# Expert weights split across the expert boundary, and gathered tokens copied out 512 wide

## The edit

1. The first four units of the next expert are split at the end of the pass before, two of them ahead of the last activation's high and low parts and two behind the gathered tokens. For the first item they are split in the router stage: ScalarE does all four ahead of the softmax's exponential, VectorE two ahead of the router's steps, one while the first gather runs, and one behind it. Four small loads (64 columns wide) stand in for the units that the last pass splits and nobody uses.
2. The norm's gain is multiplied into the normalised tokens once, by VectorE, ahead of the router's steps. For that GpSimd makes eight diagonal matrices of the gain and TensorE multiplies them by ones, which leaves the gain in all partitions of two PSUM banks; these are cleared after that (before, they were cleared ahead of the norm).
3. With that, the gathered tokens are copied out in two pieces of 512 columns on either engine.

```diff
+AHEAD = 4
@@ sync, behind the experts' loads
+            for n in range(AHEAD):
+                i = PRE + NE * E_UNITS + n
+                sp.wait_ge(s_lo, extras * E_UNITS + (i - RING + 1))
+                sp.dma_start(unit(i)[:, 0:64], mstream[n, :, 0:64]).then_inc(s_w[i % RING], 16)
@@ gpsimd, last
+            pool.wait_ge(s_c, 32)
+            pool.wait_ge(s_rj, rnum["o", 7] + 1)
+            nc.gpsimd.tensor_tensor(gdiag, ident.unsqueeze(1).to_broadcast([P, KT, P]),
+                                    par[:, V_NF1 * KT:(V_NF1 + 1) * KT].unsqueeze(2).to_broadcast([P, KT, P]),
+                                    ALU.mult).then_inc(s_gd4, 1)
@@ scalar
             norm_gain(3, V_NF1, uT3)
+            a.wait_ge(s_pu, PRE)
+            for i in range(PRE, PRE + AHEAD):
+                a.wait_ge(s_w[i % RING], 16 * (i // RING + 1))
+                act_f(pair(i)[0], unit(i), ACT.Copy).then_inc(s_hi, 1)
             a.wait_ge(s_dt, 1)
             act_f(rw(48, 2), rw(44, 2), ACT.Exp).then_inc(s_de, 1)
...
                 for g in range(2):
                     a.wait_ge(s_xg, before + g + 1)
-                    for q in range(4):
-                        k = 4 * g + q
-                        ins = act_f(xeTh[:, k, :], ps[:, 2 + g, q * P:(q + 1) * P], ACT.Copy, scale=vec(V_NF1, k))
-                    ins.then_inc(s_xh, 1)
+                    act_f(xeTh[:, 4 * g:4 * g + 4, :], ps[:, 2 + g, :].rearrange("p (k s) -> p k s", k=4),
+                          ACT.Copy).then_inc(s_xh, 1)
...
-                split_e(0, 4)
                 store_output(e)
-                split_e(4, M_PAIRS)
+                split_e(AHEAD, M_PAIRS)
...
+                split_e(E_UNITS, E_UNITS + 2)
                 act_high(FJ - 1)
                 gathered_high(e * 2 + 2)
+                split_e(E_UNITS + 2, E_UNITS + AHEAD)
@@ vector
-            V.memset(ps[:, 4:6, :], 0.0)
             V.memset(ohT, 0.0)
             norm_scale(3, xn_)
             norm_gain(3, V_NF1, uT3)
+            v.wait_ge(s_gn, 1)
+            link(V.tensor_tensor(xn_, xn_, ps[:, 4:6, :].rearrange("p b n -> p (b n)").unsqueeze(1).to_broadcast(
+                [P, TT, D]), ALU.mult))
+            V.memset(ps[:, 4:6, :], 0.0)
+            for i in range(PRE, PRE + AHEAD - 2):
+                split(i)
             v.wait_ge(s_lg, 1)
...
                     v.wait_ge(s_xh, before + g + 1)
-                    for q in range(4):
-                        k = 4 * g + q
-                        ins = V.scalar_tensor_tensor(out=xeTl[:, k, :], in0=ps[:, 2 + g, q * P:(q + 1) * P],
-                                                     scalar=vec(V_NF1, k), in1=xeTh[:, k, :].bitcast(F32),
-                                                     op0=ALU.mult, op1=ALU.subtract)
-                    ins.then_inc(s_xl, 1)
+                    V.tensor_tensor(xeTl[:, 4 * g:4 * g + 4, :], ps[:, 2 + g, :].rearrange("p (k s) -> p k s", k=4),
+                                    xeTh[:, 4 * g:4 * g + 4, :].bitcast(F32), ALU.subtract).then_inc(s_xl, 1)
...
             one_hot(0, lambda at: route[:, at:at + 1])
+            split(PRE + AHEAD - 2)
             gathered_low(0)
+            split(PRE + AHEAD - 1)
             with v.Fori(0, extras + NE) as e:
...
-                split_e(0, M_PAIRS)
+                split_e(AHEAD, M_PAIRS)
...
+                split_e(E_UNITS, E_UNITS + 2)
                 act_low(FJ - 1)
                 gathered_low(e * 2 + 2)
+                split_e(E_UNITS + 2, E_UNITS + AHEAD)
@@ tensor
+            pe.wait_ge(s_gd4, 1)
+            pe.wait_ge(s_h, 12)
+            for g in range(2):
+                ins = M(ps[:, 4 + g, :], ones, gdiag[:, 4 * g:4 * g + 4, :], start=True, stop=True)
+            ins.then_inc(s_gn, 1)
             transposes(3)
             u_ready(3)
```

More of the change, by code:

```diff
@@ L252, in build @@
         junk = wk(11264, 1024)
+        gdiag = wk(11264, 1024, "k s", k=KT)
         sq1 = wk(11264, 2048, "t d", t=TT)
@@ L261, in build @@
         s_gf = sem("final_gain_loaded")
+        s_gd4 = sem("gain_diagonals_ready")
+        s_gn = sem("gain_row_ready")
         s_ra = [sem(f"rwkv_weights_{i}") for i in range(2)]
@@ L675, in _ @@
             extras = a.value_load(itab[0:1, 0:1], min_val=0, max_val=EXTRA)
-            a.wait_ge(s_pu, PRE)
             def gathered_high(before):
```

## The program it belongs to

```python
def moe_swiglu(h, router, w1, w3, w2):
    xt = h.reshape(B * T, D)
    logits = (xt @ router).astype(jnp.float32)
    top_val, top_idx = lax.top_k(logits, TOP_K)          # 2 of 8
    gates = jax.nn.softmax(top_val, axis=-1)
    combine = jnp.sum(jax.nn.one_hot(top_idx, N_EXPERTS) * gates[..., None], axis=1)
    for e in range(N_EXPERTS):
        out = out + combine[:, e:e + 1] * swiglu(xt, w1[e], w3[e], w2[e])
    return out

# layer 1:  u = rmsnorm(h, norm_ffn[1]);  h = h + moe_swiglu(u, ...);  out = rmsnorm(h, norm_final)
def rmsnorm(x, g):
    return x * lax.rsqrt(jnp.mean(x * x, axis=-1, keepdims=True) + 1e-6) * g
def swiglu(x, w1, w3, w2):
    return (silu(x @ w1) * (x @ w3)) @ w2
```

## The kernel as it stood

| | |
|---|---|
| device time | 1787.23 us (1785.11 to 1787.93) |
| profiled execution: time, span | 1788.53 us, 1786.7 us |
| TensorE matmul busy | 1677.9 us (94%) |
| VectorE busy | 1260.3 us (71%) |
| ScalarE busy | 984.2 us (55%) |
| chain that ended last | TensorE 90%, VectorE 5%, ScalarE 3%, issue 1% |
| stage of the experts | about 750 to 1762 us: TensorE busy 998.8 of 1012 us |
| stage of norm and router, 690 to 760 us | TensorE busy 46.7, VectorE 32.7, ScalarE 23.0 us |

### Profiler output for the unedited kernel

How to read it: one execution, slowest core, us unless ns; L and a number is a source line. 1 busy time by engine, 2 the same in 40 slices (tenths; PEclk the granted TensorE clock), 3 DMA queues, 4 the chain that set the end, 5 groups by cost and what they waited for, 6 DMA issues and landing times.

```text
span 1786.7 us, 26995 instructions
## 1 busy us (share of the span) xinstructions
PE 1677.9 (94%) x10634; PEld 1411.4 (79%) x10634; DVE 1260.3 (71%) x1100; ACT 984.2 (55%) x844; POOL 32.4 (2%) x15
## 2 busy tenths in 40 slices
PE   4999988999989979599999999999999999999996
PEld 3768975999788867488888888888888788888885
DVE  4575354555465443598798798798897996987984
ACT  2312213444333442377677777776875876876773
POOL 1002300000000000000000000000000000000000
PEclk8999988999999989599999999999999999999998
DMA  3431105555544533199699699799798896996990
GB/s 160 146 142 44 50 3 212 185 175 187 195 155 165 191 116 118 44 392 374 268 388 396 266 398 378 279 398 370 279 403 311 340 395 258 400 388 259 401 375 23
DMA packets 60542, 447.95 MB, mean 251 GB/s; under 512 B 6720, under 2 KB 6848, under 8 KB 7488
## 3 DMA queue, kind: packets, MB, share of 16 engines
q1 hardware_dynamic: 59760, 443.97, 64.3%
q10 hardware_dynamic: 720, 3.05, 0.5%
HBM read 445.94 MB, written 1.05 MB: 250 GB/s over the span
## 4 chain that ended last, share of the span: by engine, by line
PE 90%; DVE 5%; ACT 3%; issue 1%; DMA 0%; DVEq 0%; ACTq 0%
PE ps L1179 88%; PE ps L1611 1%; DVE workr L1132 1%; ACT workr L701 1%; ACT L701 1%; PE ps L1191 1%; DVE mem L912 0%; ACT workr L536 0%; DVE mem L806 0%; DMA h<-x 0%; PE ps L1527 0%; ACT work L520 0%; DVE work L998 0%; DVE work L762 0%; DVE mem L898 0%
## 5 line engine op out<-in xcount | busy, mean ns | idle before, releaser
L1179 PE MATMUL ps<-pairs_r,workr 128*128 128x512 f32 x2856 | 659.8, 390 | 2.0 <-DVE workr L1004 2.0
L1179 PEld LDWEIGHTS ps<-pairs_r,workr 128*128 128x128 f32 x2856 | 536.9, 188 | 115.0 <-DVE workr L1004 2.2
L1179 PE MATMUL ps<-workr 128*128 128x512 f32 x2016 | 487.6, 395 | 15.9 <-DVE workr L1132 15.9
L1179 PEld LDWEIGHTS ps<-workr 128*128 128x128 f32 x2016 | 375.3, 189 | 95.7 <-DVE workr L1132 19.0
L1132 DVE TENSOR_TENSOR workr<-ring,workr 128x2048 fp32r<-128x2048 f32 x168 | 381.8, 2287 | 52.8 <-ACT workr L701 52.0
L1132 DVE TENSOR_TENSOR pairs_r<-ring,pairs_r 128x2048 fp32r<-128x2048 f32 x168 | 380.0, 2286 | 17.3 <-ACT pairs_r L701 16.0
L701 ACT ACTIVATE pairs_r<-ring 128x2048 fp32r<-128x2048 f32 x168 | 319.5, 1916 | 96.0 <-PE ps L1179 96.0
L701 ACT ACTIVATE workr<-ring 128x2048 fp32r<-128x2048 f32 x168 | 320.1, 1915 | 40.3 <-PE ps L1179 40.2
L1179 PE MATMUL ps<-mem 64*64 64x64 f32 (+8 forms) x3384 | 246.1, 262 | 21.9 <-DVE mem L806 11.1
L782 DVE TENSOR_TENSOR pairs_r<-ring,pairs_r 128x2048 fp32r<-128x2048 f32 x65 | 149.0, 2292 | 146.7 <-ACT pairs_r L544 146.4
L1179 PEld LDWEIGHTS ps<-mem 64*64 64x64 f32 (+5 forms) x3384 | 188.9, 150 | 77.9 <-issue 53.7
(11 more groups left out here) (188 smaller groups left out, 637.8 us busy)
## 6 DMA issues: line engine op xcount, KB each, us to landing
ring<-mstream SPq DMA_DIRECT2D x336, 1024.0 KB, 7.1
ring<-pstream SPq DMA_DIRECT2D x65, 1024.0 KB, 4.9
mem<-rstream SPq DMA_DIRECT2D x10, 2048.0 KB, 8.2
h<-x SPq DMA_DIRECT2D x1, 1024.0 KB, 6.0
mem<-rows ACTq DMA_DIRECT2D x2, 512.0 KB, 9.1
work<-tabs ACTq DMA_DIRECT2D x1, 1024.0 KB, 4.9
out<-work SPq DMA_DIRECT2D x1, 1024.0 KB, 3.9
work<-rows ACTq DMA_DIRECT2D x1, 512.0 KB, 3.3
```

The lines of the kernel that those rows point to most:

```text
L1179: ins = nc.tensor.matmul(*args, **kw)
```

## Expected

The prediction took TensorE to bound the expert stage and summed 9.1 us at the boundaries, 3 us ahead of the first expert and 1.5 us of clock to 13.6 us, forecasting 1773.7 us, range 1769 to 1779 us.

## Timing with the edit

The edit saved 1.1% of the run time.

The changed kernel took 1765.59 us (median of 4, 1763.46 to 1774.47) against 1787.36 us (median of 4, 1785.11 to 1787.93): a ratio of 0.9892, 95% interval [0.9862, 0.9922]. The profiled execution took 1774.47 us, the longest of its four, with a span of 1772.3 us; a fifth execution, which is not in the median, took 1769.12 us.

A forecast was written before the change was run, and what follows sets the result against it.

The forecast's parts named there:

- The wait ends at every inner boundary: At the seven inner expert boundaries: gathered tokens are copied out during the 5.74 us output block, so all TensorE waits go.
- A boundary is worth 1.3 us, 9.1 in all: Between experts TensorE stands still for 1.30 us; removing this at seven inner boundaries saves 7 x 1.3 = 9.1 us.
- Ahead of the first expert 3 us are won: 5.5 less a delay of 2.4: Router stage: shorter copies after the first gather save 5.5 us, VectorE's added work delays router 2.4 us; 3 us won.
- The clock returns 1.5 us at the first expert: First expert's first matmuls: with a shorter pause, TensorE's clock recovers part of 5.49 against 3.03 us, taken as 1.5 us.
- The sum, 13.6 us, and its range down to 1769 us: Whole kernel: boundaries 9.1, router stage 3 and clock 1.5 us sum to 13.6 us; predicted 1773.7, range 1769 to 1779 us.
- The way to a slower kernel: End of each pass: four more splits delay last activation's parts, TensorE waits 2.3 us in eight passes, 1792 us; chance 0.02.

## Review

### Why the prediction was right in its mechanism and wrong in its size

The main cause of the measured gain: TensorE no longer stops between experts. The expert stage took 999.3 to 999.5 us in three traces of the changed kernel and 1013.9 to 1014.0 us in two of the kernel before, 14.5 us less, and 11.8 us of it lie at the seven inner boundaries (seven periods of 126.59 us became seven of 124.89 us). It is the splitting ahead that does this, and with it the moving of a table load. With the splits ahead alone the kernel took 1771.1 us where the whole change took 1770.7 and the kernel before 1786.8; with the wide copies alone 1782.2 us.

What the early splits step over is not only the copying of the gathered tokens. In the kernel before ScalarE loaded its activation table (1.28 us) between these copies and the first split of each pass, so the load lay on TensorE's way, and the pause was 1.30 us. Without it the first low part, ready at 883.24 us, would have been there at about 881.96, when the output block ended (882.00); that is an estimate from these rows, and no kernel was run in which the load alone was moved. Such a kernel is a rival to the early splits that stays untested at the boundaries. Ahead of the first expert two runs differ in the load: with the wide copies alone it stood between the second copy and the first split and the pause was 6.2 us; with the first item's splits put back behind the gather, but ahead of the loop, it did not, and the pause was 4.8 us.

**The wait ends at every inner boundary.** Right. The prediction said that copying the gathered tokens would hide behind the 5.74 us output block; in the trace the copies are done some 4 us before their first user, and the 15.9 us of waits shrink to one of 1.5 us. The reason given for the wait, that splitting began only behind the gathered tokens, is part of it; the table load between the two is the other part, and the prediction did not see it.

**A boundary is worth 1.3 us, 9.1 in all.** This is the first term that was mis-sized: it measured 1.69 us, 11.8 in all. The profile's idle time runs from the modelled end of one matmul to the start of the next, but in an unbroken stream the next starts before that end: across the same output block and first unit TensorE needed 9.91 us with the pause and 8.29 us without, 1.62 us less where 1.30 us were called idle. Shortening the pause pays only the idle time: with the wide copies alone the pause went from 1.30 to 0.77 us and the stage gave 3.76 us over seven boundaries, 0.54 each. The other 0.3 to 0.4 us come when the pause vanishes altogether. Some 0.2 us of them are the modelled end: the block's 24 matmuls count 5.74 us, and at the 0.231 us between starts in a stream they take 5.55. The Trainium skill, TensorE: Matmul & The Clock Gate, section "Step-by-step: what each phase is for", says that the drain of one matmul overlaps the fill of the next in a stream and that an isolated one can't hide it. The trace agrees with that in kind; how the rest of the 0.3 us comes about is not shown.

**Ahead of the first expert 3 us are won: 5.5 less a delay of 2.4.** Right for the first two traces: 2.87 us, with a delay of 2.17 us. But it is not a firm number: the stage varies by 1.2 us between two traces of the kernel before (42.9 and 44.1) and by 1.5 us between three of the changed one (38.5 to 40.0), and the difference of the means is 4.0 us. In the second trace of the kernel before the router's product took 6.97 us at a granted clock of 0.50, not 5.22 at 0.68, and the router's first copy came 19.73 us into the stage, where the changed kernel had it at 19.5 to 20.2: against this trace there is next to no delay. The 6.8 us ahead of the first expert matmul, of which the prediction wanted 1.3 to be left, held a table load of 1.28 us as well; 1.5 us were left. And with the first item's splits put back behind the gather, everything else as changed, the kernel took 1769.9 us, no slower than with them: 2.0 us of the expert stage were lost and the router stage was no longer than the changed kernel's first trace had it, in part by a luckier clock in its transposes (1.97 us at 1.00, against 3.56 at 0.54).

**The clock returns 1.5 us at the first expert.** Right in direction, mis-sized: 2.7 us. After a pause of 6.8 us the first unit's 12 matmuls ran at a granted clock of 0.50, the 1.2 GHz level, in 5.49 us; after one of 1.5 us at 1.00, 2.4 GHz, in 3.02 us, and not some of this came back but all. The same page of the Trainium skill, section "What's actually happening", has a throttled state as the default, which activity releases. The two rows agree with that in kind: the lower clock stood behind the longer pause.

**The sum, 13.6 us, and its range down to 1769 us.** The step that failed is the sum's size: between the first two traces the same terms measured 11.8 + 2.7 + 2.9 = 17.4 us, and between the means of two traces before and three after the two changed stages gave 18.5 us. The boundary term was 2.7 us too small, the clock's 1.2 us. With the stages as measured the time would have been 1768.7 to 1769.8 us, at the lower edge of the range; what lies beyond that, 3.3 to 4.4 us of the 21.8, is found in no changed stage: these summed to 1038.0, 1039.3 and 1039.5 us in three traces. That they came with the sample is the likeliest reading, but the cause of this part stays open, as the three executions near 1765 us left no trace. Their mean granted clock is known: 0.978 to 0.979, against 0.975 in the traced one of 1774.5 us. The same changed kernel took 1765.6 us in the first four executions (1763.5 to 1774.5) and 1770.7 us in the next four (1769.3 to 1774.6), while the kernel before took 1787.4 and 1786.8 us beside them (the chip of the first four is not on record, so it may have been another); and the stretch of about 710 us ahead of the change took 714.2, 715.8 and 709.5 us in its three traces, 711.2 and 712.6 us in two of the kernel before. With the later executions, one of the changed kernel and two of the kernel before, the medians are 1769.6 us (9 executions) and 1787.4 us (16), 18 us apart, near what the stages show. The range was drawn for an error of the sum alone and had nothing for a drift of this kernel of several microseconds, which the kernel before, with three executions within 2.8 us, had not shown.

**The way to a slower kernel,** four more splits holding up the last activation, did not happen. VectorE had finished both early ones and stood idle for 1.35 us before the last activation was there: that activation's low part starts 0.03 us behind the end of ScalarE's high part, as in the kernel before.

**The wide copies.** The prediction counted them in and gave them no worth of their own. Beside early splits they have none that shows: 1771.1 us without and 1770.7 us with them. They save 1.2 us in the first unit by a shorter pause (2.5 us without them, first 12 matmuls in 4.40 us), and in the router stage the gain multiply and the clear of 3.2 us on VectorE's chain take back what they bring (39.07 us without, 38.5 to 40.0 with).

### What to carry to other kernels

Where the bounding engine stands still once per pass of a loop, start the next pass's supply before the pass ends, and read every instruction on the supplier's way first: here a table load of 1.28 us stood in a pause of 1.30. The idle time that the profile showed was less than what vanished with the pause, 1.30 of 1.69 us. Once the supply was early, making the copy beside it cheaper was worth nothing that shows. And if a kernel's unchanged stages hold small matmuls with pauses, compare stage by stage and not by the total: here a stretch that nobody had touched varied by 6.3 us between traces of one kernel.

### What the runs showed of the hardware

The longer the pause ahead of the first expert's dense matmuls, the lower the clock at which they began, over eight traces by degrees: 1.5 us (three traces), first 12 matmuls of 128x512 in 3.01 to 3.03 us; 2.5 us, 4.40 us; 4.8 us, 5.04 us; 6.2 us, 5.49 us; and 6.8 us (two more traces), 5.49 and 5.43 us. What stood ahead of the pause was the first gather in every case, 5.7 to 6.6 us of it at a granted clock of 0.56 to 0.65. Busy DMA engines alone do not lower it: with them busy at 97%, within the first expert of the kernel before (760 to 870 us), the granted clock was 1.00.

The time of stretches in which TensorE works on small tiles varied with the granted clock between executions of one kernel: the same 624 matmuls took 21.67 and 23.19 us in the kernel before, 23.18 to 24.77 us in the changed one, while the expert stage, dense for a thousand microseconds, repeated within 0.2 us in either kernel.

A load of ScalarE's activation table took 1.28 us each time. In the kernel before one stood ahead of the first split in each of the eight passes, and TensorE waited behind it; in the changed kernel it stood ahead of the first copy-out of the pass, and TensorE did not wait.
